# Gathers 3 to 5 take second tokens too, and the late tiles are loaded in two groups

**Trace summary.** How to read it: one execution, slowest core, us unless ns; L and a number is a source line. 1 busy time by engine, 2 the same in 40 slices (tenths; PEclk the granted TensorE clock), 3 DMA queues, 4 the chain that set the end, 5 groups by cost and what they waited for, 6 DMA issues and landing times.

```text
span 544.4 us, 8583 instructions; the slowest of 8 cores (538.2 to 544.4 us)
## 1 busy us (share of the span) xinstructions
PE 381.3 (70%) x2984; PEld 217.9 (40%) x2984; DVE 257.8 (47%) x467; ACT 130.6 (24%) x346; POOL 167.6 (31%) x148
## 2 busy tenths in 40 slices
PE   3889999899999989967456126255657566753694
PEld 3658776776898957712011015011111111100330
DVE  2620431650472861101000679848888888974401
ACT  3432424442332412100010087011111111110100
POOL 1764675932264720000000030562342333122000
PEclk9899999998999999975675556655565655655696
DMA  8999999999999999999999999999999999999695
GB/s 225 327 343 330 340 341 335 328 333 344 341 325 331 333 337 343 340 333 339 328 346 339 344 343 319 333 348 329 343 343 343 341 338 334 332 343 332 226 320 214
DMA packets 22395, 178.39 MB, mean 328 GB/s; under 512 B 3607, under 2 KB 4151, under 8 KB 4711
## 3 DMA queue, kind: packets, MB, share of 16 engines
q1 hardware_dynamic: 16962, 114.97, 62.8%
q0 software_dynamic: 5392, 62.88, 34.0%
HBM read 181.81 MB, written 0.28 MB: 334 GB/s over the span
## 4 chain that ended last, share of the span: by engine, by line
DMA 42%; PE 31%; issue 8%; DVE 8%; SPq 7%; POOL 2%; ACT 2%; DVEq 0%; ACTq 0%; POOLq 0%
DMA subkeys<-gate_table,own_t 14%; DMA ring<-in_w_query 6%; DMA ring<-in_w_out 6%; DMA ring<-in_w_k 5%; DMA later<-in_w_proj 5%; PE banks0to L1277 5%; PE banks0to L1273 5%; PE banks0to L1274 4%; SPq L450 3%; DMA stage<-in_uv,expert_index 3%; SPq L466 3%; PE banks0to L1330 3%; PE banks0to L1206 2%; DMA stage<-in_xtok 2%; PE bank L1569 2%
## 5 line engine op out<-in xcount | busy, mean ns | idle before, releaser
L526 POOL TENSOR_TENSOR w_lo<-ring,w_hi 128x512 fp32r<-128x512 f32 x64 | 86.6, 1380 | 52.8 <-ACT w_hi L570 52.1
L1206 PE MATMUL banks0to<-ring,own_t 128*32 128x512 f32 x384 | 57.2, 714 | 21.4 <-DMA ring<-in_w_query 13.7
L1544 PE MATMUL banks0to<-hn,yt 32*128 32x512 f32 x160 | 37.5, 1018 | 46.7 <-DVE yt L1144 46.2
L1273 PE MATMUL banks0to<-x_hi,w_hi 128*128 128x256 f32 x256 | 66.2, 290 | 4.0 <-DVE x_lo L410 2.7
L480 POOL DMA_INDIRECT later<-in_uv,expert_index x19 | 22.4, 1180 | 142.1 <-PE bank L1569 73.3
L1274 PE MATMUL banks0to<-x_lo,w_hi 128*128 128x256 f32 x256 | 64.7, 285 | 0.0
L570 ACT ACTIVATE w_hi<-ring 128x512 fp32r<-128x512 f32 (+1 forms) x68 | 38.9, 611 | 76.8 <-DMA ring<-in_w_k 48.7
L1273 PEld LDWEIGHTS banks0to<-x_hi,w_hi 128*128 128x128 f32 x256 | 49.4, 193 | 7.4 <-issue 7.4
L1274 PEld LDWEIGHTS banks0to<-x_lo,w_hi 128*128 128x128 f32 x256 | 49.5, 193 | 0.0
L1569 PE MATMUL bank<-later,work 128*32 128x512 f32 x160 | 35.7, 985 | 16.7 <-ACT work L741 14.6
L1277 PE MATMUL banks0to<-x_hi,w_lo 128*128 128x256 f32 x256 | 42.3, 289 | 2.2 <-POOL w_lo L526 2.0
(11 more groups left out here) (291 smaller groups left out, 544.1 us busy)
## 6 DMA issues: line engine op xcount, KB each, us to landing
ring<-in_w_k SPq DMA_DIRECT2D x16, 1024.0 KB, 16.9
ring<-in_w_q SPq DMA_DIRECT2D x16, 1024.0 KB, 17.9
ring<-in_w_query SPq DMA_DIRECT2D x13, 1024.0 KB, 32.8
ring<-in_w_v SPq DMA_DIRECT2D x12, 1024.0 KB, 19.4
ring<-in_w_out SPq DMA_DIRECT2D x11, 1024.0 KB, 22.9
ring<-in_w_idx SPq DMA_DIRECT2D x8, 1040.0 KB, 26.4
ring<-in_w_gate SPq DMA_DIRECT2D x8, 1024.0 KB, 32.6
stage<-in_w_gate SPq DMA_DIRECT2D x4, 1024.0 KB, 22.0
```

The source lines that it names most:

```text
L526: nc.gpsimd.tensor_tensor(low, w, high.bitcast(F32), ALU.subtract).then_inc(lo_ready, 1)
L1206: ins = mm(blocks(bank, b), lhsT, w[:, BW * b:BW * (b + 1)], start=first, stop=last)
L1273: mm(dst, WH[:, u, c], XH[:, k, :], start=k == 0, stop=False)
L1544: ins = mm(ps[b], WHOT[own, j % 2, :], HN[own, :], start=True, stop=True)
```

**Old kernel.**

- time, median of 3: 544.63 us
- profiled execution, its own time: 546.04 us
- its span, slowest core (cores: 538.2 to 544.4): 544.4 us
- busy PE / DVE / ACT / POOL: 381.3 / 257.8 / 130.6 / 167.6 us
- DMA moved: 178.39 MB, mean 328 GB/s
- chain that ended last, share of DMA / PE / issue / DVE: 42% / 31% / 8% / 8%

**Task.**

```python
def block_fn(xt):                       # PEER, 128 tokens
    qv = (xt @ w_query).reshape(B, PEER_BLOCK, PEER_HEADS, 2, half)
    s1 = jnp.einsum('bthd,nd->bthn', qv[..., 0, :], sub_keys[0])
    s2 = jnp.einsum('bthd,nd->bthn', qv[..., 1, :], sub_keys[1])
    v1, i1 = lax.top_k(s1, PEER_TOPK)
    v2, i2 = lax.top_k(s2, PEER_TOPK)
    cand = (v1[..., :, None] + v2[..., None, :]).reshape(..., PEER_TOPK * PEER_TOPK)
    sc, ci = lax.top_k(cand, PEER_TOPK)
    e1 = jnp.take_along_axis(i1, ci // PEER_TOPK, axis=-1)
    e2 = jnp.take_along_axis(i2, ci % PEER_TOPK, axis=-1)
    expert = e1 * PEER_KEYS + e2
    g = jax.nn.softmax(sc, axis=-1)
    u_sel, v_sel = expert_u[expert], expert_v[expert]
    act = jax.nn.gelu(jnp.einsum('btd,bthkd->bthk', xt, u_sel))
    return jnp.einsum('bthk,bthkd->btd', g * act, v_sel)
...
gate = jax.nn.sigmoid(rms_norm(h, norm_ple[i]) @ ple_gate[i])
h = h + gate * (p[i] @ ple_proj[i])
```

**Change tried.** Owners now begin with gather 3 (`OWNER_FROM`), so the plan joins the picks of 29 gathers, and rows left out still begin with gather 6 (`PLAIN`). GpSimd makes seven of the coded one-hots that ScalarE made. The gates of gathers 3 to 5 are gathered ahead of gather 6, on a semaphore of their own. The choice of mates stands ahead of the third dot product. Of the products, those of gathers 3 to 5 follow all three of their second dot products. The late tiles wait for `v_used` 29 (the first six), 30 (the next two) and 31 (the projection), where the first eight waited for 30. Banks, areas and offsets that follow from this are left out of the diff here.

```diff
...
 SLOTS = 5
 LATE_FROM = 30
 WARM = 5
+OWNER_FROM = 3
 PLAIN = 6
 OWNER_END = 26
-JOINED = PICKS - PLAIN
-FIRST_HALF = PK - PLAIN
-OWNERS = OWNER_END - PLAIN
+JOINED = PICKS - OWNER_FROM
+FIRST_HALF = PK - OWNER_FROM
+CODED = FIRST_HALF // 2
+OWNERS = OWNER_END - OWNER_FROM
 GROUP = 4
 GROUPS = (JOINED + GROUP - 1) // GROUP
 SPARED_FROM = 3
...
 def owner(n):
-    return PLAIN <= n < OWNER_END
+    return OWNER_FROM <= n < OWNER_END
+
+
+def gated_with_row(n):
+
+    return owner(n) and n >= PLAIN
 def landings(n):
-    return sum(1 + owner(m) for m in range(n % SLOTS, n + 1, SLOTS))
+    return sum(1 + gated_with_row(m) for m in range(n % SLOTS, n + 1, SLOTS))
 def layer_kernel(nc, d, out, gate_table):
...
                 if (kind, k) == LATE[0]:
                     sp.wait_ge(gates_ready, 1)
                     sp.dma_start(gate_table.rearrange("(p n) one -> p (n one)", n=PICKS), GATEF).then_inc(table_stored, 16)
+                    sp.wait_ge(v_used, LATE_FROM - 1)
+                if (kind, k) == LATE[6]:
                     sp.wait_ge(v_used, LATE_FROM)
                 if (kind, k) == LATE[-2]:
                     sp.wait_ge(v_used, LATE_FROM + 1)
...
                 count_up(IOTA, [[1, PN]], 0, 0)
                 count_up(TOKENS, [[0, B4], [1, Q]], TOKEN_BASE, 0)
-                count_up(CODE, [[P, JOINED]], P * PLAIN, 1)
-                count_up(CODEC, [[P, JOINED]], P * PLAIN - MID, 1)
-                count_up(LOW, [[P, JOINED]], P * PLAIN, 0)
-                count_up(HIGH, [[P, JOINED]], P * (PLAIN + 1), 0)
+                count_up(CODE, [[P, JOINED]], P * OWNER_FROM, 1)
+                count_up(CODEC, [[P, JOINED]], P * OWNER_FROM - MID, 1)
+                count_up(LOW, [[P, JOINED]], P * OWNER_FROM, 0)
+                count_up(HIGH, [[P, JOINED]], P * (OWNER_FROM + 1), 0)
                 pool.wait_ge(plan_set, 6)
-                nc.gpsimd.memset(LOW[:, 1:2], 0.0).then_inc(plan_ready, 1)
+                nc.gpsimd.memset(LOW[:, 0:PLAIN - OWNER_FROM], 0.0).then_inc(plan_ready, 1)
                 nc.gpsimd.memset(LOW[:, OWNERS:JOINED], float(P * OWNER_END)).then_inc(plan_ready, 1)
-                nc.gpsimd.memset(HIGH[:, 0:1], float(P * (PLAIN + 2))).then_inc(plan_ready, 1)
+                nc.gpsimd.memset(HIGH[:, 0:PLAIN - OWNER_FROM], float(P * PLAIN)).then_inc(plan_ready, 1)
                 nc.gpsimd.memset(HIGH[:, OWNERS:JOINED], 1.0e6).then_inc(plan_ready, 1)
             def key_norms(grp):
...
             pool.wait_ge(idx_ready, 1)
             for n in range(PICKS - 1):
+                if n == SLOTS:
+                    pool.wait_ge(seen_ready, 4)
+                    js = slice(CODED, FIRST_HALF)
+                    nc.gpsimd.tensor_tensor(SEEN[:, js, 1, :], SEEN[:, js, 0, :], CODEC[:, js].unsqueeze(2).broadcast_to([P, FIRST_HALF - CODED, PN]),
+                                            ALU.mult).then_inc(plan_set, 1)
                 if n == PLAIN:
+                    pool.wait_ge(gidx_ready, 1)
+                    pool.wait_ge(table_stored, 16)
+                    for m in range(OWNER_FROM, PLAIN):
+                        gather_gates(m)
                     pool.wait_ge(skip_ready, 1)
                 if n >= SLOTS:
                     pool.wait_ge(v_used, n - SLOTS + 1)
                 gather(n)
-                if n == PLAIN:
-                    pool.wait_ge(gidx_ready, 1)
-                    pool.wait_ge(table_stored, 16)
-                if owner(n):
+                if gated_with_row(n):
                     gather_gates(n)
             last = PICKS - 1
...
                 act.wait_ge(u_used, g + 1)
                 nc.scalar.activation(COEF[:, 1, g, 0:1], COEF[:, 0, g, 0:1], ACT.Gelu_apprx_tanh).then_inc(gelu_ready, 1)
                 if g == 0:
-                    act.wait_ge(gated, 1)
-                if g == PLAIN:
-                    act.wait_ge(owned, 1)
+                    act.wait_ge(folded, 1)
+                if g == OWNER_FROM:
+                    act.wait_ge(folded, 2)
                 act.wait_ge(gelu_ready, g + 1)
                 nc.scalar.activation(DG[:, g, :], DG[:, g, :], ACT.Copy, scale=COEF[:, 1, g, 0:1]).then_inc(dg_ready, 1)
                 if owner(g):
-                    act.wait_ge(u2_used, g - PLAIN + 1)
+                    act.wait_ge(u2_used, g - OWNER_FROM + 1)
                     nc.scalar.activation(COEF[:, 1, g, 1:2], COEF[:, 0, g, 1:2], ACT.Gelu_apprx_tanh).then_inc(gelu2_ready, 1)
             def who_turned(n):
-                j = n - PLAIN
+                j = n - OWNER_FROM
                 act.wait_ge(who_mm, j + 1)
                 nc.scalar.activation(WHOT[:, j % 2, :], ps[WHOBANK[j % 2]][:, 0:P], ACT.Copy).then_inc(whot_ready, 1)
...
             act.wait_ge(idx_ready, 1)
             one_hots(FIRSTH, 0)
             one_hots(SEEN[:, :, 0, :], 1)
-            for j in range(FIRST_HALF):
+            for j in range(CODED):
                 coded(j)
             gate_exp(1)
             for j in range(FIRST_HALF, JOINED):
...
                 nc.vector.scalar_tensor_tensor(out=JUNK if SPARED_FROM <= g < KEPT_FROM else row, in0=row, scalar=1.0, in1=HN2R,
                                                op0=ALU.mult, op1=ALU.mult, accum_out=COEF[:, 0, g, 0:1]).then_inc(u_used, 1)
-            def fold_gates(tiles, gates, ready):
+            def fold_gates(tiles, gates):
                 n = tiles.stop - tiles.start
                 nc.vector.tensor_tensor(DG[:, tiles, :], FOLD.unsqueeze(1).broadcast_to([P, n, Q]),
-                                        gates.unsqueeze(2).broadcast_to([P, n, Q]), ALU.mult).then_inc(ready, 1)
+                                        gates.unsqueeze(2).broadcast_to([P, n, Q]), ALU.mult).then_inc(folded, 1)
             def find_pairs():
...
                 seq(nc.vector.scalar_tensor_tensor(out=SKIP, in0=MATE, scalar=0.0, in1=TMPF, op0=ALU.is_ge, op1=ALU.mult))
                 seq(nc.vector.scalar_tensor_tensor(out=EXPF[:, joined], in0=SKIP, scalar=float(2 * ROWS), in1=EXPF[:, joined],
                                                    op0=ALU.mult, op1=ALU.add))
-                nc.vector.tensor_copy(IDX[:, joined], EXPF[:, joined]).then_inc(skip_ready, 1)
+                nc.vector.tensor_copy(IDX[:, PLAIN:PICKS], EXPF[:, PLAIN:PICKS]).then_inc(skip_ready, 1)
                 own[0] += 2
                 nc.vector.tensor_scalar(IDX[:, PICKS:PICKS + 1], EXPF[:, last], 2.0, None, ALU.mult).then_inc(dve_own, 1)
                 nc.vector.tensor_scalar(IDX[:, PICKS + 1:PICKS + 2], EXPF[:, last], 2.0, 1.0, ALU.mult, ALU.add).then_inc(dve_own, 1)
...
                 nc.vector.tensor_scalar(WHOI, MATEI, Q - 1, None, ALU.bitwise_and).then_inc(dve_own, 1)
                 dve.wait_ge(dve_own, own[0])
                 nc.vector.tensor_tensor(GIDX, MATEP, MATEN, ALU.bitwise_or).then_inc(gidx_ready, 1)
+
+            def name_mates():
+
                 seq(nc.vector.tensor_copy(WHOF, WHOI))
                 seq(nc.vector.scalar_tensor_tensor(out=WHO, in0=OWNS, scalar=float(TOKEN_BASE), in1=WHOF, op0=ALU.mult, op1=ALU.add))
                 nc.vector.tensor_tensor(WHOHOT, TOKENS[:, 0:Q].unsqueeze(1).broadcast_to([P, OWNERS, Q]),
                                         WHO[:, 0:OWNERS].unsqueeze(2).broadcast_to([P, OWNERS, Q]), ALU.is_equal).then_inc(who_ready, 1)
-                fold_gates(joined, OWNG, owned)
+                fold_gates(joined, OWNG)
             def mates_dot(g):
-                j = g - PLAIN
+                j = g - OWNER_FROM
                 dve.wait_ge(x2_mm, j + 1)
                 dve.wait_ge(u_used, g + 1)
                 nc.vector.scalar_tensor_tensor(out=JUNK, in0=PICKED[pick_slot(g)][:, 0:D], scalar=1.0, in1=low[:, :], op0=ALU.mult,
...
             def mates_weighted(g):
-                j = g - PLAIN
+                j = g - OWNER_FROM
                 if j:
                     dve.wait_ge(dg2_ready, j)
+                else:
+                    dve.wait_ge(first_gates, 16 * (PLAIN - OWNER_FROM))
                 seq(nc.vector.tensor_scalar(WHOG, TOKENS[:, 0:Q], WHO[:, j:j + 1], MATEG[:, j:j + 1], ALU.is_equal, ALU.mult))
                 dve.wait_ge(dg_ready, g + 1)
                 dve.wait_ge(gelu2_ready, j + 1)
                 nc.vector.scalar_tensor_tensor(out=DG[:, g, :], in0=WHOG, scalar=COEF[:, 1, g, 1:2], op0=ALU.mult, op1=ALU.add,
                                                in1=DG[:, g, :]).then_inc(dg2_ready, 1)
-            fold_gates(slice(0, PLAIN), GATEF[:, 0:PLAIN], gated)
+            fold_gates(slice(0, OWNER_FROM), GATEF[:, 0:OWNER_FROM])
             dve.wait_ge(rep_ready, B4)
             dot(0)
             find_pairs()
             dot(1)
             look_up()
             choose_rows()
+            choose_mates()
             dot(2)
-            choose_mates()
-            for g in range(3, PICKS):
+            name_mates()
+            for g in range(OWNER_FROM, PICKS):
                 if g == KEPT_FROM:
```

(50 more changed lines are left out.)

**Estimate beforehand.** The prediction took the kernel to be bound by DMA where the change acts. It summed 544.6 - 4.7 (hole) - 2.8 (fewer bytes) + 0.5 (loop start and gate gathers) = 537.6 us, range 534.5 to 541.5.

**Effect.** New time over old: 1.0118, so slower.

| | before | changed |
|---|---|---|
| time, median of 4 | 544.66 us (544.61 to 546.23) | 552.5 us (551.22 to 565.52) |
| ratio | | 1.0118 (95%: 1.0082 to 1.0154) |
| profiled execution: its own time, span | 546.04, 544.4 us | 552.91, 551.4 us |
| spans of the eight cores, mean | 542.2 us | 546.1 us |
| DMA, mean | 328 GB/s | 321 GB/s |

The kernel became 1.2% slower, on a forecast of 1.3% faster. In many executions one or more pairs of cores have a lower granted clock (often 0.70 to 0.76) and end about 10 us late; the ratios leave most of these out, and where I compare cores I take only those whose granted clock was 0.77 or more.

A forecast was written before the change was run, and what follows sets the result against it.

The forecast's parts named there:

- the start of the loop: Start of the gather loop: longer plan, gather 6 behind three gate gathers, gather 8 near 367 instead of 357; 0.5 us allowed.
- The late gather 6: Start of the gather loop: gather 6 stands behind three gathers of gates; covered by an allowance of 0.5 us shared with others.
- the fewer bytes: In the gathers: 79 more pairs spare an estimated 0.95 MB more, worth 2.8 us at 338 GB/s.
- the hole before the late tiles: After the last gathers: late tiles wait for product 29; sending six after product 28 fills idle DMA, a gain of 4.7 us.
- The count of pairs: In the gathers before the change: 4.2 MB spared over about 309 pairs; the change adds 79 such pairs.
- The strongest way to the other side: Late products 3 to 5 empty the DMA 8 us or more, late tiles lose half their gain: 547 us; slower 0.06.

**Why the prediction was wrong.**

The main cause of the slowdown: the change makes the products of gathers 3 to 5 wait for all six dot products of these gathers. Their buffers come free late, gather 8 goes out 12 to 17 us later than before, and the DMA, which bounds this loop, runs dry. With the products let go one by one, cores that no low clock disturbs (granted clock 0.77 or more) took 538.3 us; with the products held together (and the late tiles' waits of before) 543.3; the unchanged kernel took 538.6. With the products one by one and the old waits of the late tiles put back as well, the time was 0.9989 (0.9939 to 1.0040) of the kernel before, where the changed kernel on the same chip was at 1.0109 (1.0056 to 1.0162). From the issue of gather 0 to the start of product 28, over all eight cores of one profiled execution each, kernels with the products held together took 185.5 us (two of them) and kernels without that 181.1 (two of them) on one chip, 187.3 against 183.4 on another.

- **The step that failed: the start of the loop was allowed 0.5 us, and holding the products together alone cost about 5.** The prediction saw the danger: it said that products 3 to 5 wait for gather 5's landing and its two dot products, that gather 8 would go out near 367 us, and that gathers 6 and 7 would feed the DMA until about 371. The last of these was about right: on core 4 the DMA share was 0.81 at 368 to 370 us and 0.26 at 370 to 372. The date of gather 8 was not. The prediction timed the wait from the landing of gather 5, at 359.87 us. But the landing was not last; VectorE was. Each of the three gathers now takes a dot product and a second one, 2.29 us each: 4.94 us per gather, 352.5 to 367.1 us in all on core 4. Behind that stand the three weightings (to 369.6 us) and, in TensorE's order, gather 6's inputs of 2.09 us. Product 3 began at 369.3 us on core 4 instead of 353.6, gather 8 went out at 372.0 instead of 357.2, and the DMA share of 364 to 374 us was 0.75. Means over the eight cores put product 28 4.4 us later. The bytes account for it nearly: from 350 to 390 us a core moved 278.5 GB/s instead of 339.5 (means of the eight cores), which is 7.2 us of transfer at the earlier rate, and 2.7 us of that is not missed because there are 0.90 MB less to bring (core 4).
- **The late gather 6 was put into the same 0.5 us, and it cost nothing more only by luck.** It went out at 356.0 us on core 4 instead of 345.2, for the three gathers of gates ahead of it ran from 348.7 to 355.7. On all eight cores the DMA share of 350 to 360 us fell to between 0.68 and 0.90. With gather 6 sent ahead of the gates this dip went on all eight cores (0.98 or more), and the cores with a clock of 0.77 or more stayed at 543.2 us, since they waited for gather 8 anyway. Where the products were let go one by one a dip stayed (0.62 on one core) and cost about what the fewer bytes save: 538.3 against 538.6 us. That balance is worked out, not measured by itself.
- **A second step failed: the gain of 4.7 us from the hole before the late tiles was given back almost whole.** The hole was filled as forecast: shares of 0.99 where 0.76 and 0.30 stood. The prediction held that the last gathers would land later and that waits further on would absorb it. The kernel before with nothing changed but the late tiles' waits showed otherwise: product 31 began 20.0 us after product 28 instead of 15.8, the part behind it shrank from 29.3 to 24.7 us, and the cores with a clock of 0.77 or more took 538.6 us either way. The projection behind product 31 needs all its rows and takes 16 gate tiles in a row; once the tiles are all there, the chain behind the last product sets the end, and the delay of the last gather is not absorbed. The trace agrees in this: the second half of gather 31 was issued at 498.1 us on core 2 of the changed kernel, ahead of the late tiles at 506.1, and its product still waited for it until 525.5, 27.4 us after the issue; in the kernel before, the product began 22.0 us after the issue.
- **The fewer bytes were right.** An estimate of 0.95 MB stood against a measured 0.90 (62.88 to 61.98 MB on core 4), 2.7 us at 338 GB/s. It was overrun by the idle DMA. The count of pairs behind it does not fit: 4.2 MB are 258 rows of 16 KB, where the prediction names about 309 pairs.
- **The strongest way to the other side was the right mechanism at too small a size.** It gave 547 us for gathers that leave the DMA empty for 8 us or more and a late part that gives back half. The idle shares of 350 to 390 us add up to only about 5.6 us on the mean of the cores, but the engines were also slower while busy; the late part gave back nearly all, and the slowest core lost more than the others.

What stays open: the slowest core was 7 to 8 us later, the mean of the cores 3.9. Core 2, the slowest in the profiled execution, was 5.3 us over the mean, and no single stage holds that: 1.6 us were there when gather 0 was issued (its DMA share at 155 to 160 us was 0.68, that of the other cores 0.91 or more), 1.0 came up to product 28, 1.8 from there to product 31 (21.4 us against 19.7), 0.9 behind it. Whether the change has to do with the first of these wasn't tried. With the products one by one and the changed waits of the late tiles kept, the ratio by the slowest core is still 1.0125 (1.0043 to 1.0206), though the cores with a clock of 0.77 or more are level with before.

**What to carry to other kernels.**

In a loop bound by DMA through a few buffers, look at what releases a buffer. Here the releases of three of five buffers were batched behind one event, and that cost more than the 0.90 MB saved. Time such a release by the engine that has to finish for it, summing all its new work in order, and not only by the landing of the data. And before loading something early into idle DMA time, ask what is still in flight: here the last transfer in flight headed the longest remaining chain, and the early load pushed it.

**What the runs showed that I had not expected.**

- Right behind the hole the DMA engines were busy but slow: on core 0 of the changed kernel 380 to 390 us had a share of 0.98 at 285 GB/s, before 1.00 at 346; cores 1 to 7 showed 272 to 302 GB/s there. The packets under 512 B were not more (55 against 103), so more small packets are not the reason; the cause wasn't tried.
- The cost moved without a change in sum: with gather 6 sent ahead of the gates, about 10 us earlier, the next hole only deepened, from a DMA share of 0.96 to 0.48 at 360 to 370 us on core 0, against the kernel with the products held together and the late tiles' waits of before.
